# Two-layer encoder trunk on eight cores: h1 of fourteen blocks transposed by DMAs instead of TensorE, the last output projection of layer 0 ahead of two transposes, and a new order of first loads in layer 1

## The edit

1. h1 of blocks 0 to 13 (`by_dma`) is no longer transposed by TensorE and copied out by ScalarE. VectorE writes it to four buffers of its own (hb1), and SyncE issues four DMA transposes, 128 rows each, straight into h1T, ahead of the seventh weight load of the iteration. Readers of h1T (TensorE's df, GpSimd's store to HT) wait for the semaphore of these DMAs. VectorE's norm no longer waits for t1 to have read hb.
2. In iteration i = 16 the last output projection, "out" of block 15, comes ahead of the transposes of h1 of block 14; VectorE does the first four of that block's pool chunks ahead of norm1 of block 14.
3. In layer 1 SyncE issues the weight loads 6 and 7 ahead of the load of P, and the load of X for block 0 ahead of the one of Wo.

```diff
@@ -166,6 +166,7 @@
             rs = [sbt(ph, "rs%d" % i, [128, 4], F32) for i in range(2)]
             rt_ = [sbt(ph, "rtmp%d" % i, [128, 4], F32) for i in range(2)]
             hb = [sbt(ph, "hb%d" % i, [128, D], BF16) for i in range(4)]
+            hb1 = [sbt(ph, "hb1_%d" % i, [128, D], BF16) for i in range(4)]
             hT = sbt(ph, "hT", [128, 8, 512], BF16)
             Ue = [sbt(ph, "Ue%d" % i, [128, 8, 514], BF16) for i in range(2)]
             Ve = [sbt(ph, "Ve%d" % i, [128, 8, 528], BF16) for i in range(2)]
@@ -202,6 +203,7 @@
             h_done = sem("l0_h_done")
             ss1_zero = sem("l0_ss1_zero")
             h1_done = sem("l0_h1_done")
+            h1T_in = sem("l0_h1T_in")
             edge_u_done = sem("l0_edge_u_done")
             edge_v_done = sem("l0_edge_v_done")
             t1_done = sem("l0_t1_done")
@@ -220,6 +222,9 @@
             PART3A = (("az", 6), ("az", 7), ("ab", 2), ("ab", 3))
             PART3B = (("bv", 8), ("bv", 9), ("bz", 10), ("bz", 11))
             order, loads = [], []
+
+            def by_dma(name, i):
+                return name == "t1" and i < NU - 2
 
             def tiles_of(kind, i, c):
                 return [(kind, i, c % 2 * 4 + ec) for ec in range(4)]
@@ -255,7 +260,8 @@
                 if i < NU:
                     for kind, c in PART1:
                         in_group(i, kind, c)
-                order.extend(("t1", i - 2, r) for r in range(4))
+                if i > NU:
+                    order.extend(("t1", i - 2, r) for r in range(4))
                 if i < NU:
                     for kind, c in PART2:
                         in_group(i, kind, c)
@@ -384,7 +391,14 @@
                         if i + 1 < NU:
                             load_x(i + 1)
                         n_in = (12 if i < NU else 0) + 2 + (4 if i <= NU else 0)
-                        for _ in range(n_in):
+                        for n in range(n_in):
+                            if n == 6 and by_dma("t1", i - 2):
+                                if i >= 3:
+                                    e.wait_ge(*full("df", i - 3, 7))
+                                    e.wait_ge(ht_out, 16 * (i - 2))
+                                for r in range(4):
+                                    e.wait_ge(h1_done, 4 * (i - 2) + r + 1)
+                                    e.dma_start_transpose(out=h1T[:, :, r * 128:(r + 1) * 128], in_=hb1[r][:]).then_inc(h1T_in, 16)
                             load_w(w)
                             w += 1
                         if i <= NU:
@@ -396,6 +410,8 @@
                     dcv = DCb[:].rearrange("p (k j) -> p k j", k=2)
 
                     def transposes(name, i, done):
+                        if by_dma(name, i):
+                            return
                         for r in range(4):
                             bv = bank(name, i, r)[:].bitcast(BF16)
                             e.wait_ge(done, 4 * i + r + 1)
@@ -406,6 +422,9 @@
                             ins.then_inc(*fill(name, i, r))
 
                     def transposed(name, i):
+                        if by_dma(name, i):
+                            e.wait_ge(h1T_in, 64 * (i + 1))
+                            return
                         for r in range(4):
                             e.wait_ge(*evd(name, i, r))
 
@@ -514,12 +533,12 @@
                             transposed("t", i)
                             for kind, c in PART1:
                                 inproj(i, kind, c)
+                        if i == NU:
+                            out_by_k(NU - 1)
                         transposes("t1", i - 2, h1_done)
                         if i < NU:
                             for kind, c in PART2:
                                 inproj(i, kind, c)
-                        if i == NU:
-                            out_by_k(NU - 1)
                         transposed("t1", i - 2)
                         df(i - 2)
                         if i < NU:
@@ -693,9 +714,7 @@
                     def norm(i):
                         statistics(0, SQ0[i])
                         for r in range(4):
-                            if i >= 3:
-                                e.wait_ge(*full("t1", i - 3, r))
-                            elif i:
+                            if i:
                                 e.wait_ge(*full("t", i - 1, r))
                             e.scalar_tensor_tensor(out=hb[r][:], in0=xr[r][:] if i == 1 else xn[:, r, :], scalar=rs[0][:, r:r + 1], in1=g0r[:],
                                                    op0=ALU.mult, op1=ALU.mult).then_inc(h_done, 1)
@@ -704,11 +723,15 @@
                     def norm1(i):
                         statistics(1, SQ1[i])
                         for r in range(4):
-                            if i + 2 < NU:
-                                e.wait_ge(*full("t", i + 2, r))
+                            if by_dma("t1", i):
+                                if i and r == 0:
+                                    e.wait_ge(h1T_in, 64 * i)
+                            elif i == NU - 2:
+                                e.wait_ge(*full("t", NU - 1, r))
                             else:
                                 e.wait_ge(*full("t1", i - 1, r))
-                            e.scalar_tensor_tensor(out=hb[r][:], in0=xr[r][:], scalar=rs[1][:, r:r + 1], in1=g1r[:],
+                            dst = hb1[r] if by_dma("t1", i) else hb[r]
+                            e.scalar_tensor_tensor(out=dst[:], in0=xr[r][:], scalar=rs[1][:, r:r + 1], in1=g1r[:],
                                                    op0=ALU.mult, op1=ALU.mult).then_inc(h1_done, 1)
                         e.memset(ss[1][:], 0.0).then_inc(ss1_zero, 1)
 
@@ -852,6 +875,8 @@
                     for m in range(8):
                         residual(0, m)
                     for i in range(2, NU + 2):
+                        if i == NU:
+                            pool(NU - 1, 0, 4)
                         norm1(i - 2)
                         if i < NU:
                             products(i, 0)
@@ -870,7 +895,7 @@
                                 if i == NU - 1:
                                     conv(i, m)
                         if i == NU:
-                            pool(NU - 1, 0, 8)
+                            pool(NU - 1, 4, 8)
                             for m in range(8):
                                 residual(NU - 1, m)
 
@@ -942,8 +967,11 @@
                     for i in range(2, NU + 2):
                         j = i - 2
                         casting = 3 <= i < 11
-                        for r in range(4):
-                            e.wait_ge(*evd("t1", j, r))
+                        if by_dma("t1", j):
+                            e.wait_ge(h1T_in, 64 * (j + 1))
+                        else:
+                            for r in range(4):
+                                e.wait_ge(*evd("t1", j, r))
                         e.dma_start(out=HT[j], in_=HF[:, 0:4096]).then_inc(ht_out, 16)
                         if casting:
                             for n in range(3):
@@ -1149,12 +1177,12 @@
                                      (gfr[:], gf_d.partition_broadcast(128))):
                         e.dma_start(out=dst, in_=src).then_inc(const_in, 16)
                     load_w(5)
+                    load_w(6)
+                    load_w(7)
                     e.wait_ge(pq_out, 64 * NG)
                     load_p(0)
+                    load_x(0)
                     e.dma_start(out=Wo[:], in_=wb_out1[:, :].rearrange("(k p) d -> p k d", p=128)).then_inc(const_in, 16)
-                    load_w(6)
-                    load_x(0)
-                    load_w(7)
                     for i in range(1, NU):
                         for m in range(8):
                             if m == 3:
```

## What the kernel has to compute

```python
def even_layer(x, g, w_in, conv_w, pool_w, pool_scale, w_out):      # layer 0
    h = rmsnorm(x, g)
    p = jnp.einsum('bsd,de->bse', h, w_in)                          # 1024 -> 6144
    a_h, a_b, a_c, a_z, b_v, b_z = jnp.split(p, EVEN_SPLITS, axis=-1)
    y_a = short_conv_mixer(a_h, a_b, a_c, conv_w) * jax.nn.silu(a_z)
    y_b = multiscale_pool_mixer(b_v, pool_w, pool_scale) * jax.nn.silu(b_z)
    y = jnp.concatenate([y_a, y_b], axis=-1)
    return x + jnp.einsum('bse,ed->bsd', y, w_out)                  # 2048 -> 1024

def odd_layer(x, g, w_in, sgu_norm_g, sgu_ws, sgu_bs, fnet_w, w_out):   # layer 1
    h = rmsnorm(x, g)                                               # this is h1
    p = jnp.einsum('bsd,de->bse', h, w_in)                          # 1024 -> 5120
    c_u, c_v, c_z, d_f, d_z = jnp.split(p, ODD_SPLITS, axis=-1)
    y_c = chunked_sgu(c_u, c_v, sgu_norm_g, sgu_ws, sgu_bs) * jax.nn.silu(c_z)
    y_d = fourier_mixer(d_f, fnet_w) * jax.nn.silu(d_z)
    y = jnp.concatenate([y_c, y_d], axis=-1)
    return x + jnp.einsum('bse,ed->bsd', y, w_out)
```

## Where the time went without the edit

| | us |
|---|---|
| time, median of 3 runs (lowest to highest) | 3760.26 (3759.11 to 3761.56) |
| the profiled execution's own time | 3763.22 |
| its span, slowest core (all cores) | 3761.7 (3745.4 to 3761.7) |
| PE busy | 3599.9 (96%) |
| DVE busy | 1950.8 (52%) |
| ACT busy | 1241.0 (33%) |
| POOL busy | 213.3 (6%) |

### Profiler output for the unedited kernel

The page is one execution under the profiler, slowest core; times in us unless marked ns, Lnnn a source line. Parts: engine busy times, 40 slices in busy tenths (PEclk is TensorE's granted clock), DMA queues, the critical chain, the costliest instruction groups (busy, mean ns, idle before and its releaser), DMA issues. The chain is left out here.

```text
span 3761.7 us, 56621 instructions; the slowest of 8 cores (3745.4 to 3761.7 us)
## 1 busy us (share of the span) xinstructions
PE 3599.9 (96%) x18621; PEld 1764.6 (47%) x18952; DVE 1950.8 (52%) x3904; ACT 1241.0 (33%) x2714; POOL 213.3 (6%) x308
## 2 busy tenths in 40 slices
PE   6999999999999999999999679899999999999997
PEld 2444444444444444444444377344444444444443
DVE  2456645645565456556546565454554444444544
ACT  3233333333343334334323255222222222222232
POOL 1000100010001000000000100000000000000000
PEclk9999999999999999999999889999999999999999
DMA  9897877886777677767764598755555555554551
GB/s 204 162 248 211 226 214 213 230 229 224 226 218 239 212 240 215 230 203 225 237 202 163 183 283 263 235 163 165 168 157 159 172 173 179 169 157 157 163 168 50
DMA packets 521339, 746.64 MB, mean 198 GB/s; under 512 B 15712, under 2 KB 425952, under 8 KB 513760
## 3 DMA queue, kind: packets, MB, share of 16 engines
q1 hardware_dynamic: 472816, 589.00, 52.1%
q0 software_dynamic: 48240, 154.00, 15.3%
HBM read 643.16 MB, written 153.09 MB: 212 GB/s over the span
## 5 line engine op out<-in xcount | busy, mean ns | idle before, releaser
L435 PE MATMUL bk<-s_hT,s_ring 128*128 128x512 bf16 x5640 | 1248.4, 380 | 21.8 <-DMA s_ring<-wb_in 9.7
L435 PEld LDWEIGHTS bk<-s_hT,s_ring 128*128 128x128 bf16 x5760 | 562.7, 98 | 696.9 <-issue 26.9
L1223 PE MATMUL bk<-s_h,s_ringb 128*128 128x512 bf16 x3000 | 666.7, 380 | 19.2 <-DMA s_ringb<-wb_in 14.1
L1223 PEld LDWEIGHTS bk<-s_h,s_ringb 128*128 128x128 bf16 x3072 | 298.9, 98 | 378.5 <-issue 24.6
L463 PE MATMUL bk<-s_ring,s_YG 128*128 128x512 bf16 x1750 | 384.7, 379 | 2.2
L463 PEld LDWEIGHTS bk<-s_ring,s_YG 128*128 128x128 bf16 x1792 | 174.9, 98 | 208.3
L828 DVE TENSOR_TENSOR s_xr<-bk,s_xr 128x512 f32<-128x512 f32 x128 | 87.2, 691 | 348.5 <-PE bk L463 316.3
L1436 DVE TENSOR_TENSOR s_xq<-bk,s_xq 128x512 f32<-128x512 f32 x128 | 88.5, 692 | 335.4 <-PE bk L1268 335.4
L567 ACT ACTIVATE s_YG<-bk 128x512 bf16<-128x512 f32 x256 | 152.8, 597 | 297.1 <-PE bk L435 297.1
L1268 PE MATMUL bk<-s_Wo,s_GC 128*128 128x512 bf16 x1008 | 239.7, 379 | 0.8
L1268 PE MATMUL bk<-s_Wo,s_GZ 128*128 128x512 bf16 x992 | 238.9, 379 | 1.7
(11 more groups left out here) (142 smaller groups left out, 3802.5 us busy)
## 6 DMA issues: line engine op xcount, KB each, us to landing
s_ring<-wb_in SPq DMA_DIRECT2D x200, 1024.0 KB
s_ringb<-wb_in SPq DMA_DIRECT2D x128, 1024.0 KB, 7.4
s_ring<-wb_out SPq DMA_DIRECT2D x60, 1024.0 KB
s_xr<-x SPq DMA_DIRECT2D x68, 512.0 KB, 9.7
X<-s_xr POOLq DMA_DIRECT2D x64, 512.0 KB, 4.3
s_xq<-X SPq DMA_DIRECT2D x64, 512.0 KB, 9.5
y<-s_xq POOLq DMA_DIRECT2D x64, 512.0 KB, 8.2
s_xn<-x SPq DMA_DIRECT2D x14, 2048.0 KB, 15.9
```

Of the source, the lines that this page charges most:

```text
L435: ins = e.matmul(out=bank(*key)[:], lhsT=sv[:, k, ec * 128:(ec + 1) * 128], rhs=h[:, k, :], start=(k == 0), stop=(k == 7))
L1223: ins = e.matmul(out=bank(*key)[:], lhsT=sv[:, k, m * 128:(m + 1) * 128], rhs=h[:, k, :], start=(k == 0), stop=(k == 7))
```

## On the chip

New time over old: 1.0058, so slower.

The change made the kernel slower: 3782.26 us (median of 12 runs) against 3761.83 us before (12 runs), a ratio of 1.0058 with a 95% interval of 1.0041 to 1.0076. The predicted 3728 us, its range of 3712 to 3778 us and its direction all missed. The profiled execution took 3782.95 us.

A forecast was written before the change was run, and what follows sets the result against it. TensorE was taken to bound layer 0; 28 us gained from the transposes, 1 us lost at layer 0's end and 5 us gained in layer 1 made 32 us less, 3760 - 32 = 3728 us, range 3712 to 3778 us.

The forecast's parts named there:

- The gain on TensorE from dropping its 32 transposes an iteration: Layer 0, TensorE's matmul stream: removing h1's transposes from 14 iterations saves 2.0 us each, 28 us on the bounding path.
- the DMAs' room: Layer 0: four transposing DMAs have about 17 us for 1 MB before df reads h1T, so they land in time.
- strongest other way: Layer 0: transposes hold SyncE's queue or engines; 8 us late per iteration gives 3840 us, 4 us 3784; slower 0.21.
- The end of layer 0: Output projection put ahead covers TensorE's 8.69 us h1 wait, but pool chunks, norm1, transposes and copy leave 1 us lost.
- The first block of layer 1: Reordered loads remove TensorE's 12.34 us weight wait, but Wo, queued behind X, delays VectorE's gating: 5 us of 12 kept.

## Review

### Why the prediction was wrong

The main cause: in each iteration the four DMAs that transpose h1 hold SyncE's queue for about 13 us and load the DMA engines with 1 MB in 256-byte pieces, and the two together make the weight loads behind them late, on one core of each pair. The slowest core waited 25.0 us for weights and 9.0 us for the transposes in 13 iterations, and its iterations took 1684.0 us; before, the slowest core's took 1673.9 us, and 1660.8 us on the cores that never waited. With the transposes replaced by DMAs of 256 bytes they took 1637.6 us on the cores that never waited, and the kernel 3748 us instead of 3782 (the first was timed beside 3759.7 us for the kernel before, the second beside 3761.8 us). The whole change timed again on another chip took 3772 us beside 3759 us, a smaller loss of the same kind.

- The gain on TensorE from dropping its 32 transposes an iteration, forecast as 14 x 2.0 = 28 us, was right in kind and nearly in size. With DMAs of 256 bytes in the place of the transposes it measured 1.78 us an iteration, 25 us for 14, on cores that had no wait before or after. On the faster core of each pair in the changed kernel 14 to 17 us of it were left against 1660.8 us before.
- The step that failed is the DMAs' room. The prediction gave them 17 us until df, the product that reads h1T, and its sum priced nothing else. They mostly kept that: df waited 0 to 12.4 us in total. The sum left out what stands behind them in the same queue. One iteration of a slow core shows the chain: transposes on SyncE from 536.41 to 549.61, the next weight load only then, TensorE idle 5.77 us from 580.76 for a load that took 33.5 us to land, and a stretch at a mean granted clock of 0.66 behind that. With DMAs of 256 bytes instead, the same load on the same core took 15.7 us. On core 1 the 13 iterations were 46.4 us over the 1637.6 us of a core that never waits; 34.0 us are the waits, and 10.2 us are four stretches behind waits in which the clock fell to the lower level. 2.2 us stay unexplained.
- The prediction's strongest other way named the right place (the transposes keep SyncE's queue or the engines, and the loads behind come late) and had it at 21%, with prices of 8 us or 4 us late in each iteration. Measured on core 1 it was 46.4 us in 13 iterations, 3.6 us each, of which 2.6 us are waits. That its 3784 us for 4 us late lies near the measured 3782 us is in part luck: the slowest core before was already 13.1 us over its own floor, and the gains to be set against the loss were smaller than the 32 us that it used. The word "or" was wrong: holding the queue alone for the same time, with 256-byte DMAs, left the kernel at 3746 and 3748 us; plain copies of the same bytes in the same pieces, which hold the queue for less, gave 3758.6 us, 10 us more than DMAs of 256 bytes but no slower than the kernel before; plain copies with the queue held gave 3788 and 3792 us. My second theory, that the engines' time alone did it, fell with the same runs.
- Transposing costs a little by itself, but not the loss: 6.5 to 6.8 us of the 16 engines' time an iteration against 5.0 us for plain copies in the same pieces. The Trainium skill, "Advanced Engine Details and Errata", section "X-Bar Transpose (TRN2)", says that "TRN2 transpose DMAs are as fast as regular DMAs" and gives 350 to 400 GB/s. Here they took about a third more engine time than plain DMAs of the same pieces, beside other traffic, and the measurement decides.
- The end of layer 0 was forecast at 1 us lost and lost about 5 us (median of the eight cores 138.9 us before, 143.7 us after; with the DMA transposes alone and this part undone 139.2 us). The prediction had seen that VectorE bounds the projection there and that the copy of h1T stands open, but not how much: the projection waited 11.8 us for pool chunks on the slowest core, and df 2.88 us for the copy.
- The first block of layer 1 was forecast at 5 us gained and lost about 4 us (median 102.0 us before, 106.1 us after; with the DMA transposes alone and the old order of loads 98.5 us, so that by this measure the new order costs 7.6 us). The prediction named Wo, queued behind X, and VectorE's gating as what needs it, and mis-sized it: it kept 5 us of the 12. The projection behind the gating product needs PSUM banks that VectorE empties, and VectorE's first step there waits for Wo. TensorE waited 12.2 to 19.8 us for it, in place of 7.7 to 12.3 us for weights.

What stays open: why one core of each pair carries nearly all of the loss. In ten runs of the changed kernel the cores of a pair lay 8 to 47 us apart, and the slower side changes between runs. That the two compete for something would fit; no run here tested it. Nor was the loss of the last two parts timed by itself.

### What to carry to other kernels

Price a DMA that takes work from the bounding engine by what stands behind it in its queue and by the engines' spare share in the stretch that follows, not only by when its own result is needed. A delay that is free by itself can cost more than the gain once there is traffic too: here the kernel took 3748 us with neither, 3747 us with the delay alone, 3759 us with the traffic and a shorter delay, and 3790 us with the traffic and the full delay. When a load order is changed, look for each consumer of the load that was put back, including the one that only frees a buffer.

### What the runs showed of the hardware

- Issuing a DMA holds SyncE for a time that depends on the DMA and on what is already under way: in the middle 0.54 us for 256 bytes (up to 4.7 us), 2.8 us for 256 KB in pieces of 256 bytes, and 2.4 us, up to 9.3 us, for a transpose of 256 KB. A weight load of 1 MB held it 0.37 us in the middle and 5.2 us at most in the kernel before, and 0.59 us and 13.3 us in the changed one (core 6). From the first to the last of four transposes it was held 12 to 14.5 us on average, where four DMAs of 256 bytes took 5.0 to 5.9 us.
- A wait of 5.77 us in a dense stream of matmuls was followed by 10 us at a mean granted clock of 0.66, 0.33 us a matmul instead of 0.22. On core 1 the clock fell at four waits of 2.9 to 5.3 us, which cost 10.2 us beside their own length; its other waits, of up to 2.0 us, had no fall, and neither had one of 3.0 us on core 0.
- The cores of a pair lay further apart in the changed kernel: 6 to 10 us in the profiled execution of the kernel before (6 to 17 us in 17 further runs), 31 to 38 us in the profiled execution of the changed one.
